# Constant matmuls on TensorE during the waits of norms, LayerNorm, routing and the end of a two-layer hybrid decoder kernel

**Trace summary.** How to read it: one execution, slowest core, us unless ns; L and a number is a source line. 1 busy time by engine, 2 the same in 40 slices (tenths; PEclk the granted TensorE clock), 3 DMA queues, 4 the chain that set the end, 5 groups by cost and what they waited for, 6 DMA issues and landing times.

```text
span 1378.7 us, 28607 instructions
## 1 busy us (share of the span) xinstructions
PE 1274.0 (92%) x12158; PEld 1006.3 (73%) x12158; DVE 832.4 (60%) x1887; ACT 415.8 (30%) x688; POOL 402.6 (29%) x189
## 2 busy tenths in 40 slices
PE   4999999998899999999999969995799999999995
PEld 2799889888789998997999968894354545455453
DVE  2499999385354444334999984776054644266346
ACT  3433474452333333234334734533100000000001
POOL 0299879600000000001899995000100000000000
PEclk9999999999999999999999999997799999999997
DMA  9776533535287775541544335278299999999971
GB/s 384 296 285 258 185 105 124 175 112 224 90 320 260 258 261 202 170 148 49 172 145 147 107 104 172 90 268 331 107 408 421 423 422 420 421 420 406 396 328 39
DMA packets 54248, 332.68 MB, mean 241 GB/s; under 512 B 6544, under 2 KB 8208, under 8 KB 36592
## 3 DMA queue, kind: packets, MB, share of 16 engines
q1 hardware_dynamic: 52928, 327.67, 61.9%
q0 software_dynamic: 1200, 3.28, 0.7%
HBM read 325.80 MB, written 5.13 MB: 240 GB/s over the span
## 4 chain that ended last, share of the span: by engine, by line
PE 63%; DVE 17%; DMA 9%; POOL 6%; ACT 2%; issue 2%; SPq 1%; DVEq 0%; POOLq 0%; ACTq 0%
PE ps L926 15%; PE ps L652 11%; PE ps L654 10%; PE ps L653 10%; PE ps L955 7%; DVE ps L1332 6%; POOL wlo L567 3%; DMA gbuf<-in_moe 3%; PE ps L696 3%; DMA raw<-in_stream 2%; DMA ada<-in_ada 2%; PE ps L719 2%; PE ps L917 2%; DVE wlo L1260 2%; POOL prod L587 2%
## 5 line engine op out<-in xcount | busy, mean ns | idle before, releaser
L652 PE MATMUL ps<-xn_hi,whi 128*128 128x320 f32 x1168 | 371.8, 318 | 23.7 <-POOL wlo L567 14.8
L654 PE MATMUL ps<-xn_hi,wlo 128*128 128x320 f32 x1168 | 363.5, 311 | 0.0
L653 PE MATMUL ps<-xn_lo,whi 128*128 128x320 f32 x1168 | 363.4, 311 | 0.0
L567 POOL TENSOR_TENSOR wlo<-raw,whi 128x1024 fp32r<-128x1024 f32 x100 | 263.2, 2653 | 89.4 <-ACT whi L990 89.2
L990 ACT ACTIVATE whi<-raw 128x1024 fp32r<-128x1024 f32 x192 | 201.9, 1058 | 206.6 <-PE ps L654 119.3
L652 PEld LDWEIGHTS ps<-xn_hi,whi 128*128 128x128 f32 x1168 | 222.0, 190 | 35.2 <-POOL wlo L567 17.8
L653 PEld LDWEIGHTS ps<-xn_lo,whi 128*128 128x128 f32 x1168 | 222.0, 190 | 1.0
L654 PEld LDWEIGHTS ps<-xn_hi,wlo 128*128 128x128 f32 x1168 | 221.7, 190 | 0.0
L1260 DVE TENSOR_TENSOR wlo<-raw,whi 128x1024 fp32r<-128x1024 f32 x92 | 112.1, 1222 | 153.5 <-ACT whi L990 153.5
L1332 DVE SCALAR_TENSOR_TENSOR ps<-upad,cols,ps 128x256 f32<-128x256 f32 x464 | 185.9, 481 | 0.0
L926 PE MATMUL ps<-gbuf,xg 128*32 128x352 f32 x1536 | 120.4, 470 | 13.7 <-DVE xg L1718 10.1
(11 more groups left out here) (274 smaller groups left out, 1642.9 us busy)
## 6 DMA issues: line engine op xcount, KB each, us to landing
raw<-in_stream SPq DMA_DIRECT2D x210, 512.0 KB, 4.1
gbuf<-in_moe SPq DMA_DIRECT2D x36, 1408.0 KB, 14.8
dbuf<-in_moe SPq DMA_DIRECT2D x36, 1408.0 KB, 15.2
ubuf<-in_moe SPq DMA_DIRECT2D x36, 1408.0 KB, 16.9
ada<-in_ada SPq DMA_DIRECT2D x24, 2048.0 KB, 8.0
out_cc<-packed SPq DMA_DIRECT2D x2, 1080.0 KB, 9.2
wrg<-in_wrg SPq DMA_DIRECT2D x2, 1024.0 KB, 20.9
cc_stage<-in_cc SPq DMA_DIRECT2D x2, 960.0 KB, 7.5
```

The costliest lines, as they stand in the source:

```text
L567: e.tensor_tensor(wlo[:, s, :], raw[:, s, :], whi[:, s, :].bitcast(F32), ALU.subtract).then_inc(lo_pool, 1)
L652: e.matmul(out, w[0], x2[0], start=start, stop=False)
L653: e.matmul(out, w[0], x2[1], start=False, stop=False)
L654: return e.matmul(out, w[1], x2[0], start=False, stop=stop)
```

**Starting point.**

| what | value |
|---|---|
| median of 3 runs | 1380.58 us (1379.63 to 1383.35) |
| the profiled execution: span | 1378.7 us |
| TensorE matmul busy | 1274.0 us (92%) |
| VectorE busy | 832.4 us (60%) |
| ScalarE busy | 415.8 us (30%) |
| GpSimd busy | 402.6 us (29%) |
| DMA | 332.68 MB, mean 241 GB/s |
| chain that ended last, by engine | PE 63%, DVE 17%, DMA 9%, POOL 6%, ACT 2% |

**Computes.**

```python
def trunk(x, c, ...):
    for l in range(DEPTH):                      # DEPTH = 2
        mod = silu(c) @ ada_w[l] + ada_b[l]     # shift, scale, gate, six of 1024
        hn = rmsnorm(x, norm1_g[l]) * (1 + sc1) + sh1
        xr, yr, ga, gb, gate_a, gate_b = split(hn @ w_in[l])
        ya = (gelu(yr) * rg_lru(causal_conv4(xr))) @ w_branch_a[l]
        v = silu(layernorm(causal_conv31(ga * sigmoid(gb))))
        yb = v @ w_branch_b[l] + b_branch_b[l]
        x = x + (1 + g1) * ((sigmoid(gate_a) * ya + sigmoid(gate_b) * yb) @ w_out[l])
        hn2 = rmsnorm(x, norm2_g[l]) * (1 + sc2) + sh2
        f = swiglu(hn2) if l == 0 else moe_swiglu(hn2)   # layer 1: top 2 of 8 experts
        x = x + (1 + g2) * f
    return rmsnorm(x, final_norm_g), states
```

**Patch.** A helper issues matmuls of the constant `ones` by 256 columns of the constant table `cst` into PSUM banks that nobody reads at that time. It is called between the sums and the spread of each norm but the first, behind the spreads, behind the first modulation slices, behind LayerNorm's spread, five times around the routing (12 and 20 matmuls in two of them; single ones of 128 columns between the router's matmuls), and behind the last scatter. No wait is added or removed.

```diff
+IDLE_SLOTS, IDLE_ROWS = 12, 20
...
-            def norm(n):
+            def idle_work(bank, n):
+                for _ in range(n):
+                    e.matmul(ps[bank][:, 0:2 * P], ones[:], cst[:, 0:2 * P], start=True, stop=True)
+
+            def norm(n, before=3, after=2, bank=7):
                 stat(ab, {i: (sq_ready, NT * n + i + 1) for i in range(NT)}, N_BANK[n])
+                idle_work(bank, before)
                 e.wait_ge(rcp_ready, (1, 3, 4, 6, 7)[n])
                 spread_lanes(rstd, rstd_done, N_BANK[n])
+                idle_work(bank, after)
...
-            norm(0)
+            norm(0, 0, 0)
             e.wait_ge(pick2_ready, 5)
             for slot in range(NA):
                 rows(slot, slot, 16, adas[0][slot])
                 turn(slot)
+            idle_work(7, 3)
...
                 spread_lanes(rstd, rstd_done, VAR_BANK)
+                idle_work(7, 4)
                 plain(b + BB, b + BB + 2, v, lambda k: (ln_silu, NT * l + k + 1))
                 main(b + BB + 2, b + WO, (q_hi, q_lo), lambda k: (v_ready, NT * l + k + 1))
                 main(b + WO, b + PER_LAYER, xs, lambda k: (m_ready, NT * l + k + 1))
-                norm(2 * l + 1)
+                norm(2 * l + 1, 3, 2 if l == 0 else 5)
...
                 mm = e.matmul(ps[0][32 * j:32 * j + 32, 0:T], csil[:, k, :], hn[:, k, :], start=k < 4, stop=k >= 4)
+                if k < NT - 1:
+                    e.matmul(ps[7][:, 0:P], ones[:], cst[:, 0:P], start=True, stop=True)
...
             to_tokens(1, 0, NT).then_inc(r_pe, 1)
+            idle_work(0, 2)
             e.wait_ge(r_dve, 2)
...
             to_tokens(2, 0, NT).then_inc(r_pe, 1)
+            idle_work(0, IDLE_SLOTS)
             e.wait_ge(r_dve, 3)
...
             mm.then_inc(r_pe, 1)
+            idle_work(1, 2)
             e.wait_ge(r_dve, 4)
             e.wait_ge(hn_part, 6)
...
             mm.then_inc(r_pe, 1)
+            idle_work(1, IDLE_ROWS)
             e.wait_ge(routed, 1)
...
             scatter(end, 0, NGL)
             scatter(end, 1, NGL)
+            idle_work(0, 6)
             e.wait_ge(acc_done, end * 8)
-            norm(4)
+            norm(4, 3, 0, 0)
```

**Predicted.** TensorE bounds most of the kernel, but where the change acts it waits for ScalarE, VectorE or a transfer at half clock. Gains put at some 4.5 to 5 us gave 1376.0 us, between 1372.8 and 1380.3.

**Effect.** The edit saved 0.58% of the run time.

| | median | runs |
|---|---|---|
| before | 1380.15 us | 5 (1378.31 to 1383.35) |
| after the change | 1372.61 us | 5 (1370.30 to 1375.60) |

The ratio is 0.9942, with a 95% interval of 0.9925 to 0.9959: 7.5 us faster, where 4.6 had been forecast, and 0.2 us under the low end of the range. The profiled execution has a span of 1370.6 us, 8.1 us less than before.

The account below looks back on a forecast made before the run.

Parts of the forecast that it names:

- the first expert: First expert's products, starting at half clock behind the gather: at full clock some 1.9 us less, expert loads moving with them.
- the two LayerNorms: Half clock in LayerNorm: layer 0's worth up to 1.7 us, layer 1's a smaller gain, perhaps 1 us, not read.
- the last norm's spread: Spread of the last norm at the end: 1.45 us at half clock, about 0.7 at full.
- the token rows' transfer: First expert's gather waits for the token rows' write, 17.14 us behind weight loads; no faster routing on TensorE moves that.
- Behind the first norm little is left: Stretch behind the first norm: little gain left, since the transfers pace it; no size given.
- The price: Constant matmuls cost 0.4 us each: four in LayerNorm 1.6 us, twenty behind the routing 8 us, ending before the first product.
- The rival by which the clock stays low: Behind the routing, twenty take 16 us, pushing experts back some 6 us; time near 1386; no separate chance given.

**Why the prediction was right in its direction and too small.**

The prediction added up real matmuls that ran at half clock behind a wait: 1.9 us at the first expert, up to 1.7 and perhaps 1 in the two LayerNorms and about 0.7 at the last norm's spread. It called the sum 4.5 to 5 us, though these terms make 5.3, and forecast 1376.0 us. The kernel took 1372.61. Besides the kernels before and after the change, six with a part of the change or a smaller matmul were timed and traced; "traces" below are those eight. Norm 1 stands ahead of layer 0's feed-forward part, norm 2 ahead of layer 1.

**The main cause.** The gain is TensorE's real matmuls behind a wait running at full instead of half clock, because constant matmuls kept TensorE at work through the wait. With the same matmuls in the same places, cut to 8 columns and 32 rows of output, the kernel took 1381.26 us against 1381.24, a ratio of 1.0000 (0.9984 to 1.0016). So the gain hangs on their work, and with it on the clock: the mean granted clock was 0.964 to 0.969 in the ten runs of that kernel, 0.963 to 0.969 in 27 of the kernel before beside it, and 0.989 to 0.990 in five of the change. The larger part comes with norms 1 and 2: with their constant matmuls alone the kernel took 1375.79 us against 1380.79 (ratio 0.9946 to 0.9977), 5.0 us of the 7.5, and its clock was 0.970 to 0.974 in eight runs against 0.963 to 0.968 in 20 of the kernel before.

**"The largest such place is the first expert": the term was about right, but most of the gain lies elsewhere.** Forecast were 1.9 us. The stretch of the first products fell from 21.62 to 19.78 us, and its clock is 1.00 from the start; it took 19.8 to 20.0 us in all three traces with the routing's constant matmuls and 21.6 to 22.6 in the five without. With the constant matmuls of the norm before the router and of the routing alone the kernel took 1379.78 us against 1381.24; the interval, 0.9974 to 1.0001, allows 0 to 3.6 us. That the token rows' transfer sets when this stretch begins held too: TensorE finished the router's matmuls later by some 4 us, since single constant matmuls stand between them, and of that about 1.2 us remained when the gathered tokens arrived (from norm 3's last residual to them 39.9 us before, 41.1 after; with the matmuls cut to 8 columns it took 41.2 as well, so even that isn't surely their cost).

**The norms were left out of the sum: that is the step that failed.** The change puts constant matmuls at norms 1 and 2, but the prediction gave these norms no term, and none to layer 1's waits ahead of its LayerNorm. In the trace before, the stretch from 636.1 to 648.2 us behind norm 2 has a clock of 0.86, which is 3.4 us at half clock, and the chain that ended last runs through its matmuls:

```profile
636.64 5.38 PE ps L679 x16
642.02 1.73 PE ps L683 x16
643.75 8.40 PE ps L696 x31
```

TensorE is the chain here, so time saved on its matmuls counts until another engine's chain is the longer. That comes soon; after the change the chain passes through VectorE's and ScalarE's scaling of the tiles (`bb`) first:

```profile
636.53 0.61 ACT bb L1056
...
637.18 1.68 PE ps L680 x6
```

So of the 1.7 us that half of 3.4 would be, 0.93 came. The stretch took 12.1 to 12.9 us in four traces without the constant matmuls of norms 1 and 2 and 11.2 us in four with them. Around norm 1 the means are 54.1 and 53.1 us, but the two ranges overlap (53.4 to 54.9 and 52.4 to 53.9); the clock from 350 to 362 us was 0.86 in all four without and 1.00 in all four with. A third place came with these two norms: the waits of layer 1 ahead of its LayerNorm took 40.4 to 40.9 us in the four traces without them and 37.9 to 38.6 us in the four with. The last constant matmul ahead of it is over 170 us away, and TensorE's two waits there were the same, 6.5 and 2.2 us before, 6.5 and 2.3 after; what differs is how much of the stretch ran at half clock behind them (a mean clock of 0.87 against 0.93). Behind the second wait, from 840 to 853 us, it was 0.87 in all four traces without and 1.00 in all four with. The three differences of the means, 1.0, 1.5 and 2.4 us, add up to 4.8 before rounding, beside the 5.0 us measured with those norms alone.

**"In layer 0's LayerNorm the clock of 0.83 over 10 us means 3.4 us at half, worth up to 1.7 us": the half clock was there and the worth was nothing.** The constant matmuls filled the wait (4.1 us in two waits, then 0.6) and the clock rose to 1.00, but the stretch lasted 11.60 us before and 11.60 us after. Behind it VectorE splits the activated tiles one after the other and then multiplies `xc`, one instruction of 2.7 us; that chain sets the end, and TensorE only waited for it longer. Layer 1's was the same: 76.94 us at a clock of 0.98 before, 76.95 at 1.00 with the constant matmuls of the start and the LayerNorms alone. That kernel took 1379.13 us against 1380.79, 1.7 us less (1.0 to 4.4), and the start explains most of that: it took 12.9 us in all four traces that have its three constant matmuls, and 14.2 to 14.3 us in three of the four others. "Behind the first norm little is left, since the transfers pace that stretch" was thus wrong by about 1 us.

**"The last norm's spread took 1.45 us; at full it should take about 0.7": it turned into a loss of 0.8 us in the trace.** Six constant matmuls behind the last scatter didn't keep the clock up through the 5.4 us of residuals (they had ended 1.1 us into them; the clock was 1.00 up to 1358 us and 0.50 from 1361 us on), so the three before the spread ran at half clock, 2.86 us where the wait for the reciprocal was 1.6. Without those nine the kernel took 1372.98 us in another group of runs, at a ratio of 0.9936 to the kernel before; beside the change's 0.9942 that is the right sign and within the intervals, so the times don't show the loss.

**The price was right.** Estimated were 0.4 us for one constant matmul and an end of the twenty before the first product. They took 8.83 us, 0.44 each, and ended 0.08 us before it, which is narrow. At half clock, at the end, three took 2.86 us, 0.95 each. The rival by which the clock stays low and the twenty take 16 us did not come.

**The sum.** From the means of the traces: norms and layer 1's waits 4.8, start 1.0, first expert 2.5, less 0.5 in the routing and 0.8 at the end, is 7.0 us, beside 7.5 measured. Two errors of the forecast pulled against each other: 2.7 us for LayerNorms that gave none and 0.7 for an end that lost, against some 6 us in places that had no term or next to none. Without the terms that came to nothing the forecast would have been some 3 us further off; in that part its nearness is luck.

**What stays open.** Why layer 1's waits were fast in every trace with the constant matmuls of norms 1 and 2 isn't shown, and the two norms weren't tried apart. Those kernels come there 2 to 4 us earlier; whether that decides which wait is followed by half clock wasn't tried. And 2.1 of the 8.1 us between the two profiled executions are chance: amid the experts TensorE waits some 3 us for the gate weights, and the stretch around that took 25.2 us after and 27.3 before, but also 27.3 in the kernel without the end's constant matmuls, whose code is the same as the changed one's up to there, and 24.1 with the matmuls of 8 columns.

**What to carry to other kernels.**

Cheap constant matmuls that hold TensorE's clock through a wait pay where TensorE's own matmuls are the chain behind the wait (norm 2: 12.6 to 11.2 us in the mean), up to the point where another engine's chain is the longer, and give nothing where another engine's chain runs on behind it (LayerNorm: 11.60 us at either clock). So for every stretch at half clock, ask which engine the chain of waits follows next before counting half of it as gain, and go through all the places that the edit touches, not only those with the lowest clock in the profile's 40 slices. A constant matmul that still runs when the awaited data arrive is a delay: count it at half clock unless the stretch before it is shown at full (0.44 us each behind the routing, 0.95 each at the end).

**What was not expected of the hardware.**

The same code got different clocks in different executions. The start without full constant matmuls ran 3.4 us at half clock in three traces and not at all in a fourth (14.2 to 14.3 against 12.9 us). The Trainium skill, "TensorE: Matmul & The Clock Gate", section "What's actually happening", says that how many matmuls run at the low clock varies from run to run with the gate's phase at the kernel's start; the traces agree that it varies, by those numbers, and no run here shows whether the phase is the reason.

Half clock can also stay away, or come, far from where work was added: layer 1's waits, over 170 us behind the last constant matmul, took 38.3 us in the mean with the constant matmuls of norms 1 and 2 and 40.7 without. A stretch at half clock in one trace is therefore no sure cost of that place; eight traces told which were regular (norm 2) and which were not (the wait amid the experts).
